# Hybrid decoder layer on eight cores: other order of the first three chunks' work, other PSUM banks for the first scores and the last outputs

## The diff under test

Four things change; the arithmetic is the same.

- The first `qk_transpose` and `scores` write `p7`, the bank that `o_` writes next, in place of `p3`. So `qk_transpose(0)` no longer waits for the rotary of chunk 2; `project(b_gv(0))`, which writes `p2`, does.
- The order of the first three chunks' work: on DVE the masks' set-up and `vp_(0)` come before the rotary of chunk 2, and `rt(4)`, `rt(5)` go later; on POOL `gnr_(0)` and `lnr_(1)` come before `rot(2)`, `yr(0)` before `lnr_(2)`, and `rs(4)`, `rs(5)` last; on ACT `rg` comes earlier, `on(1)` and `s_bf(1)` come after `gg(2)`, and square and scaling of chunk 4 come just before `wo(0)`; on PE `project(b_rg(1))` comes before `o_(1)`.
- The loads of `x` for chunks 4 and 5 wait for the weights `w_gg`, the loads of `w_out`'s second half wait for `w_gu`, and those of chunks 6 and 7 come after these.
- The last four outputs have four pairs of banks: `pr`, `pq`, `ps` (`p4`, `p5`) and `pt` (`p6`, `p7`). `out(G - 2)` comes ahead of `y_transpose(G - 1)`, which now writes `p6`, and neither it nor `out(G - 1)` waits for an earlier output to be read.

```diff
-        p4, p5, p6, p7 = [... psum_tensor(f"p{i}", [128, 512], F32) for i in range(4, 8)]
+        ps = es.enter_context(nc.psum_tensor("ps", [128, D], F32))
+        pt = es.enter_context(nc.psum_tensor("pt", [128, D], F32))
+        p4, p5, p6, p7 = ps[:, 0:512], ps[:, 512:1024], pt[:, 0:512], pt[:, 512:1024]
+        b_sc = lambda g: p7 if g == 0 else p3
-        b_z = lambda c: pr[:] if c in (G - 4, G - 2) else pq[:]
+        b_z = lambda c: {G - 4: pr[:], G - 2: ps[:], G - 1: pt[:]}.get(c, pq[:])
-        b_yT = lambda c: p5 if c == 0 else p4
+        b_yT = lambda c: {0: p5, G - 1: p6}.get(c, p4)
...
@@ SP
             front(3)
+            e.wait_ge(s_["dve_s4"], 3)
+            load(s4b[:], s4[1:2, :], "s4")
+
+            e.wait_ge(d_["w_gg"], 32)
             front(4)
             front(5)
-            front(6)
-            front(7)
-            e.wait_ge(s_["dve_s4"], 3)
-            load(s4b[:], s4[1:2, :], "s4")
-            e.wait_ge(d_["w_gg"], 32)
+            e.wait_ge(d_["w_gu"], 32)
             for k in range(4):
                 if k == 2:
                     qk_transpose(2)
                 if k >= 2:
                     e.wait_ge(s_["act_wo"], k - 1)
                 load(wo_stage[k % 2][:], wout_d[(4 + k) * 128:(5 + k) * 128, :], f"wo{k % 2}")
+                if k >= 2:
+                    front(4 + k)
@@ POOL
             rs(3)
-            rs(4)
             e.wait_ge(d_["c2"], 16)
             rot(0)
-            rs(5)
             rot(1)
             lnr_(0)
-            rot(2)
             gnr_(0)
             ln(0)
             lnr_(1)
+            rot(2)
             ln(1)
+            yr(0)
             lnr_(2)
-            yr(0)
             gnr_(1)
             yr(1)
             ln(2)
+            rs(4)
+            rs(5)
@@ PE: in qk_transpose and scores (and where ACT and DVE read them) p3 becomes b_sc(g); then
             project(b_v(1), 1, O_RV, "pe_v")
-            e.wait_ge(s_["dve_rot"], 3)
             qk_transpose(0)
...
             e.wait_ge(d_["w_gv"], 32)
+            e.wait_ge(s_["dve_rot"], 3)
             project(b_gv(0), 0, O_GV, "pe_gv")
...
             project(b_rg(0), 0, O_RG, "pe_rg")
+            project(b_rg(1), 1, O_RG, "pe_rg")
             e.wait_ge(s_["act_on"], 1)
             o_(1)
-            project(b_rg(1), 1, O_RG, "pe_rg")
...
             e.wait_ge(s_["dve_T"], n_state(G - 1))
+            e.wait_ge(s_["dve_hT"], G)
+            e.wait_ge(s_["dve_ug"], G)
+            out(G - 2)
             y_transpose(G - 1)
-            e.wait_ge(s_["dve_zt"], G - 3)
-            out(G - 2)
-            e.wait_ge(s_["dve_zt"], G - 2)
             out(G - 1)
@@ ACT
             sq(3)
-            sq(4)
             xs(3)
-            xs(4)
-            sq(5)
             qkT_(0)
             s_bf(0)
             qkT_(1)
             vh_(0)
             on(0)
+            rg(0)
             vh_(1)
+            rg(1)
             vh_(2)
-            rg(0)
-            rg(1)
-            on(1)
-            s_bf(1)
             rg(2)
             gg(0)
             gg(1)
             gg(2)
+            on(1)
+            s_bf(1)
+            sq(4)
+            xs(4)
             wo(0)
             hT_half(3)
             wo(1)
             yT_(0)
             yT_(1)
+            sq(5)
@@ DVE
             rt(3)
-            rt(4)
             rot_cos(0)
             rot_sin(0)
-            rt(5)
             rot_cos(1)
             rot_sin(1)
-            rot_cos(2)
-            rot_sin(2)
-            vp_(0)
-            vp_(1)
-            vp_(2)
             (set-up of wsTb and cmask4, as before)
+            vp_(0)
+            rot_cos(2)
+            rot_sin(2)
+            vp_(1)
             mask(0)
             state(0)
+            vp_(2)
...
             ug_yg(0)
+            rt(4)
             ug_yg(1)
             hT_half(3)
             ug_yg(2)
+            rt(5)
```

More of the change, by code:

```diff
@@ L137, in build_program @@
         pr = es.enter_context(nc.psum_tensor("pr", [128, D], F32))
-        p4, p5, p6, p7 = [es.enter_context(nc.psum_tensor(f"p{i}", [128, 512], F32)) for i in range(4, 8)]
+        ps = es.enter_context(nc.psum_tensor("ps", [128, D], F32))
+        pt = es.enter_context(nc.psum_tensor("pt", [128, D], F32))
         pq0, pq1, p2, p3 = pq[:, 0:512], pq[:, 512:1024], pr[:, 0:512], pr[:, 512:1024]
-        p4, p5, p6, p7 = p4[:], p5[:], p6[:], p7[:]
+        p4, p5, p6, p7 = ps[:, 0:512], ps[:, 512:1024], pt[:, 0:512], pt[:, 512:1024]
         b_qk = lambda c: (pr[:], pq[:], pr[:])[c] if c < N0 else pq[:]
+        b_sc = lambda g: p7 if g == 0 else p3
         b_v = lambda c: (p5, p6, p5)[c] if c < N0 else p5
@@ L221, in _ @@
             front(3)
-            front(4)
-            front(5)
-            front(6)
-            front(7)
             e.wait_ge(s_["dve_s4"], 3)
@@ L228, in _ @@
             e.wait_ge(d_["w_gg"], 32)
+            front(4)
+            front(5)
+            e.wait_ge(d_["w_gu"], 32)
             for k in range(4):
@@ L403, in qk_transpose @@
                 for h in range(8):
-                    ins = e.transpose(p3.bitcast(BF16)[:, h * 128:(h + 1) * 128], qk[g % 2][:, h * 128:(h + 1) * 128], identb[:])
+                    ins = e.transpose(b_sc(g).bitcast(BF16)[:, h * 128:(h + 1) * 128], qk[g % 2][:, h * 128:(h + 1) * 128], identb[:])
                 ins.then_inc(s_["pe_qkT"], 1)
@@ L410, in scores @@
                     hs = slice(h * 128, (h + 1) * 128)
-                    ins = e.matmul(p3[:, hs], lhsT=qkT[:, 512 + h * 128:512 + (h + 1) * 128], rhs=qkT[:, hs], start=True, stop=True)
+                    ins = e.matmul(b_sc(g)[:, hs], lhsT=qkT[:, 512 + h * 128:512 + (h + 1) * 128], rhs=qkT[:, hs], start=True, stop=True)
                 ins.then_inc(s_["pe_sc"], 1)
@@ L691, in qkT_ @@
                     e.wait_ge(s_["pe_o"], g)
-                e.activation(out=qkT[:], in_=p3.bitcast(BF16), func=AF.Copy).then_inc(s_["act_qkT"], 1)
+                e.activation(out=qkT[:], in_=b_sc(g).bitcast(BF16), func=AF.Copy).then_inc(s_["act_qkT"], 1)
             def yT_(c):
@@ L925, in mask @@
                     e.wait_ge(s_["pe_o"], g)
-                e.tensor_tensor(out=h4(msT[:]), in0=h4(p3), in1=h4(cmask4[:]),
+                e.tensor_tensor(out=h4(msT[:]), in0=h4(b_sc(g)), in1=h4(cmask4[:]),
                                 op=ALU.mult).then_inc(s_["dve_msk"], 1)
```

## The computation

```python
# x (16, 2048, 1024) f32; chunk = 128 positions; 4 gMLP groups and 4 retention heads of 128
mod = silu(c) @ w_ada + b_ada; shift, scale, gate = split(mod, 3)
h = rmsnorm(x, g_pre) * (1 + scale) + shift
gu, gv, gg, rq, rk, rv, rg = split(h @ w_in)          # seven blocks of 512 columns
# gMLP, within a chunk
y_gmlp = gu * (tril(w_s) @ group_layernorm(gv, ln_g) + b_s) * silu(gg)
# retention, chunkwise
q, k = rotary(rq), rotary(rk) * 128**-0.5
scores = (q @ k.T) * decay_mask
o = scores @ rv + (q * q_decay) @ state
state = state * chunk_decay + (k * k_decay).T @ rv
y_ret = group_layernorm(o, gn_g) * silu(rg)
y = rmsnorm(concat(y_gmlp, y_ret) @ w_out, g_post)
return x + gate * y
```

## Baseline

| what | value |
|---|---|
| time, median of 3 (lowest to highest) | 667.13 us (667.11 to 667.98) |
| profiled execution: time, span of the slowest core | 668.79 us, 667.3 us |
| spans of the 8 cores | 661.2 to 667.3 us |
| busy PE, DVE, ACT, POOL | 89%, 61%, 48%, 56% of the span |
| mean of one: square of a chunk (ACT L668), scaling of a chunk (ACT L674) | 1045 ns, 1138 ns |

### Profiler output for the unedited kernel

The page is one execution under the profiler, slowest core; times in us unless marked ns, Lnnn a source line. Parts: engine busy times, 40 slices in busy tenths (PEclk is TensorE's granted clock), DMA queues, the critical chain, the costliest instruction groups (busy, mean ns, idle before and its releaser), DMA issues.

```text
span 667.3 us, 13071 instructions; the slowest of 8 cores (661.2 to 667.3 us)
## 1 busy us (share of the span) xinstructions
PE 592.6 (89%) x3466; PEld 288.4 (43%) x3466; DVE 405.1 (61%) x1234; ACT 317.0 (48%) x730; POOL 374.0 (56%) x502
## 2 busy tenths in 40 slices
PE   0179878999999999899999999999999999999975
PEld 0123434544444444444544444444444444445431
DVE  1036634866777666765686666766676668666544
ACT  2234146654445555555545455545555555544241
POOL 2135162556556666666666556666666667666640
PEclk9999888999999999999999999999999999999997
DMA  8999999452435444444334444344444432233324
GB/s 147 197 322 199 194 189 205 122 97 95 127 82 110 127 128 126 127 115 103 115 112 127 110 114 124 99 127 127 127 127 126 113 111 80 88 91 93 95 80 157
DMA packets 85614, 86.00 MB, mean 129 GB/s; under 512 B 63400, under 2 KB 68904, under 8 KB 85544
## 3 DMA queue, kind: packets, MB, share of 16 engines
q1 hardware_dynamic: 77528, 72.59, 38.9%
q0 software_dynamic: 8016, 12.58, 12.6%
HBM read 65.76 MB, written 16.78 MB: 124 GB/s over the span
## 4 chain that ended last, share of the span: by engine, by line
POOL 35%; PE 21%; DMA 17%; DVE 13%; issue 11%; ACT 2%; POOLq 1%; DVEq 1%; SPq 0%; ACTq 0%
DMA qkT<-qk 12%; POOL xb L325 6%; POOL qk L300 5%; POOL qk L299 5%; DMA stage<-w_ada 5%; DVE tmpz L961 5%; POOL vln L291 5%; POOL lnr L283 4%; POOL gnr L307 4%; PE pr L393 4%; PE p L393 3%; PE pq L393 3%; DVE lnst L866 3%; PE pq L454 3%; PE pq L461 2%
## 5 line engine op out<-in xcount | busy, mean ns | idle before, releaser
L393 PE MATMUL pr<-w_in_sb,hT 128*128 128x512 bf16 x760 | 175.1, 380 | 0.0
L706 ACT ACTIVATE vh<-pr,lnb,lnr 128x128 f32<-128x128 f32 x120 | 45.2, 458 | 190.1 <-POOL lnb L285 190.1
L393 PE MATMUL p<-w_in_sb,hT 128*128 128x512 bf16 x520 | 123.5, 381 | 0.0
L393 PE MATMUL pq<-w_in_sb,hT 128*128 128x512 bf16 x512 | 118.5, 385 | 1.6 <-DVE tmpz L961 1.4
L393 PEld LDWEIGHTS pr<-w_in_sb,hT 128*128 128x128 bf16 x760 | 73.2, 98 | 84.3 <-issue 3.6
L454 PE MATMUL pq<-w_out_sb,yT 128*128 128x512 bf16 x480 | 108.5, 379 | 0.0
L280 POOL TENSOR_TENSOR lnr<-lnmv,eps 128x4 f32<-128x4 f32 x32 | 6.4, 201 | 180.7 <-DVE lnmv L870 180.7
L952 DVE TENSOR_SCALAR zra<-zss 128x1 f32<-128x1 f32 x32 | 6.8, 214 | 134.1 <-ACT junk L740 134.1
L393 PEld LDWEIGHTS pq<-w_in_sb,hT 128*128 128x128 bf16 x512 | 48.8, 99 | 57.4 <-issue 4.8
L454 PEld LDWEIGHTS pq<-w_out_sb,yT 128*128 128x128 bf16 x480 | 46.9, 98 | 56.7
L393 PEld LDWEIGHTS p<-w_in_sb,hT 128*128 128x128 bf16 x520 | 47.7, 98 | 48.4 <-issue 0.8
(11 more groups left out here) (135 smaller groups left out, 855.0 us busy)
## 6 DMA issues: line engine op xcount, KB each, us to landing
xf<-x SPq DMA_DIRECT2D x32, 512.0 KB, 4.2
xb<-x SPq DMA_DIRECT2D x32, 512.0 KB, 3.3
out<-xb SPq DMA_DIRECT2D x32, 512.0 KB, 2.7
w_in_sb<-w_in POOLq DMA_DIRECT2D x10, 512.0 KB, 28.8
stage<-w_ada POOLq DMA_DIRECT2D x8, 512.0 KB, 13.8
stage<-w_ada POOLq DMA_DIRECT2D x2, 1024.0 KB, 53.0
xb<-w_in SPq DMA_DIRECT2D x3, 512.0 KB, 10.9
gp<-w_in SPq DMA_DIRECT2D x2, 512.0 KB, 14.4
```

Source lines behind the costliest of these rows:

```text
L393: ins = e.matmul(ps, lhsT=hT[c % 3][:, k, :], rhs=w_in[:, k, col0:col0 + 512], start=(k == 0), stop=(k == 7))
L706: ins = e.activation(out=vh[:, qs], in_=b_gv(c)[:, qs], func=AF.Identity, scale=lnr[c % 2][:, q:q + 1], bias=lnb[c % 2][:, q:q + 1])
```

## Expected

The prediction took TensorE's waits for chains through other engines to bound the head, and VectorE's chain the end. Savings of 5.3 + 0.5 = 5.8 us took 667.1 to 661.3 us, range 657.5 to 665.0; chance of faster 0.86.

## Measured

About level: a run takes 0.31% more time than it did.

The changed kernel takes 669.7 us where the kernel before takes 667.61 us (medians of 8 runs each): ratio 1.0031, 95% interval 1.0021 to 1.004. It is slower by 0.3%; 0.9% faster was forecast.

What follows compares the result with a forecast made beforehand.

Steps and rivals of the forecast that it cites:

- the chains in the head: First three chunks: TensorE waits of 2.62 and 4.00 us vanish, about 4 us for vh of chunk 2 appears.
- The gain of 5.3 us: Head: second y transposition, at 113.33 us before, expected at about 108 us, 5.3 us less.
- a gain at the head should reach the end whole: Loop between the ends: TensorE, busy nine tenths and more, keeps its order, so the head's 5.3 us survives.
- the way to the other side: Head: late w_out loads hold ScalarE at wo(0) until 111 us, hT of chunk 3 2 us later; 668.7 us.
- the sum: Whole kernel: 5.3 us at the head plus 0.5 us at the end, 5.8 us saved.
- the end, 0.5 us earlier: Last outputs: TensorE gains over 4 us, but VectorE's chain of 3.66 us per output leaves about 0.5 us.

## Afterwards

### Why the prediction was wrong

**The main cause.** The change brings TensorE through the first three chunks about 4 us sooner, loses all of it to a DMA transposition that it put behind later loads, and falls behind by the lower clock that follows this wait. On the mean of the eight cores the second y transposition came at 108.2 us in place of 111.9 us, and scores of chunk 2 started at 114.2 us, where they had started at 114.1 us. They need chunk 2's q and k, transposed by DMA; that transposition follows two w_out loads of 512 KB in SP's queue, and the change holds these back until the weights w_gu have landed (issue at 89.9 us in place of 84.9 us on the slowest cores). The transposition landed at 114.1 us in place of 111.5 us, with TensorE idle for 2.3 us. Then, from scores of chunk 2 to the projection of q and k of chunk 3, TensorE took 4.3 us in place of 2.6 us, as its products ran at the lower clock, and at the last o product the changed kernel was 2.0 us behind; the new end added 0.5 us. With the x loads of chunks 4 and 5 and the w_out loads put back, and all else changed, no core waited there, scores started at 111.3 us and the kernel took 666.6 us, ratio 0.9993 to the kernel before, in place of 1.0031. With ScalarE also squaring output 29 before it copies the last yT, the kernel took 666.62 us, ratio 0.995, where the changed kernel took 672.93 us on the same chip, ratio 1.0042.

**Right: the chains in the head.** It was forecast that the other bank and the earlier norms take away two waits of TensorE, 2.62 us for the rotary of chunk 2 and 4.00 us for the normalized o of chunk 0, that it then waits about 4 us for vh of chunk 2, and that the second y transposition stands at about 108 us. Measured on the slowest core: both waits gone, 3.67 us for vh, 108.7 us. The gain of 5.3 us was sized too high even so: its starting point, 113.33 us, was that of the slowest core before, where the mean of the cores is 111.9 us. The gain was 4.6 us from slowest core to slowest core and 3.7 us on the mean.

**Wrong: "a gain at the head should reach the end whole".** This step failed. The prediction followed the chains through GpSimd, ScalarE and VectorE and stopped at the y transposition, one projection before the next thing that TensorE needs from elsewhere; the wait for that thing it put at nothing. In the kernel before, the transposed q and k of chunk 2 had landed at 111.5 us on the mean of the cores and been used at 114.1 us: 2.6 us of slack, which a gain of 3.7 us uses up even if the landing does not move. On the slowest core it was 5.1 us (110.4 and 115.5 us). The same trace showed 18.8 us from issue to landing. The runs showed in its place a landing 2.6 us later, a wait of 2.3 us and nothing left of the gain at scores of chunk 2.

**Half right: the way to the other side.** The prediction named the w_out loads behind w_gu as the strongest way to a longer time, but charged them to ScalarE's scaling of w_out, which would stand until 111 us and hold up hT of chunk 3. That scaling began at 104.46 us, and hT of chunk 3 followed at 105.50 us (110.10 us before). What the loads held up was the transfer queued behind them.

The Trainium skill, "DMA: Bandwidth & Descriptors", section "Queues, rings and completion order", says that each DMA engine takes the descriptors of one ring in order and alternates between the rings that have work, packet by packet. The trace agrees: on the slowest core the 256-byte packets of the transposition began as the w_out loads ahead of them ended (99.4 us; these landed at 98.7 and 101.6 us) and took 15.1 us beside the packets of the software queue, that of POOL's weight loads; from 100 to 110 us there are 668 of the transposition and 672 of 2 KB of the software queue.

**Not in the sum: TensorE's clock.** On the slowest core of the changed kernel TensorE waits 3.65 us for hT of chunk 3, then 2.98 us for the transposition; after each the granted clock stood at 1.2 in place of 2.4 GHz for some microseconds, and a projection of eight products took 3.17 and 3.11 us instead of 1.89 us. Before, TensorE was busy from 113 us on at 2.4 GHz, because it came later than what it needed. On the one core of the changed kernel with the shortest wait for the transposition (1.41 us) the products behind it ran at 2.4 GHz, and scores of chunk 3 came 16.4 us after those of chunk 2, as before (16.6 us in the mean); on the other seven it took 18.0 to 19.1 us.

**Wrong: the end, 0.5 us earlier.** The prediction took 0.5 us off for four pairs of banks at the last four outputs. The mechanism was right: VectorE's chain of 3.66 us for each output sets the end, and ScalarE squares output 29 only behind the copy of the last yT. The size was read from the slowest core, where output 30 ran at 1.2 GHz (6.48 us) and the end took 26.0 us. On cores that kept 2.4 GHz (3.61 us) it took 23.2 us, and the chain had no gap to close. With the change it takes 25.1 to 25.2 us on every core: 0.8 us less on two cores, 2 us more on two, 0.5 us more in the mean. With output 29 squared ahead of that copy it took 23.2 us on every core, and the kernel 667.18 us, ratio 0.9996.

**What stays open.** The new head with the old end, and the old head with the new end, each came to 1.0006 of the kernel before, with intervals of about 0.0014 to either side, and the whole to 1.0031 and 1.0042. The landing of the transposition differs between the runs (113.2 us on the mean of the cores with the old end, 114.1 and 117.0 us in the two profiles of the changed kernel), so the halves needn't add; why it differs was not tried. Putting the loads back moved the x loads, the w_out loads and the issue of the transposition (91.1 to 88.2 us) together; which of the three counts most was not separated, nor what the software queue's packets beside the transposition cost. And with the loads back, of 4.2 us at the y transposition 2.8 us are left at scores of chunk 2, 1.7 us at scores of chunk 3 and 1.3 us at the last o product. Up to scores of chunk 3 the chain of waits of the slowest core goes through an x load, still behind the w_out loads, that was issued at 104.7 us and landed at 116.5 us; it was not followed further.

### What to carry to other kernels

When a change makes an engine ready sooner, look up everything that it takes in next, with the slack of each in the trace before, and go on until something has more slack than the gain; a DMA that has landed just ahead of its use is the next bound. A load moved back in a queue holds up what stands behind it: here a transposition landed 2.6 us later. A wait of TensorE can cost more than its length: here the products behind it ran at the lower clock and took 1.7 us more. Read a stretch at the end from several cores before sizing it: the slowest core can be the one with an exception, here a lower clock.

### What the runs showed of the hardware that was not expected

The same DMA transposition (128 x 1024, bf16) took 3.4 us from issue to landing with both DMA queues empty, and 18.8 to 25.0 us on the slowest cores behind two w_out loads and beside a busy software queue. Beside it, its packets of 256 bytes and the software queue's of 2 KB went out nearly one for one (668 and 672 from 100 to 110 us in the changed kernel). Its issue alone held SP for 5.50 us right behind these loads in the changed kernel, 2.11 us in the kernel before, 6.3 us after them. After the same idle time of 1.91 us one output product of the kernel before took 3.61 us on two cores and 4.92 to 6.57 us on the other six.
